# Feed-forward up projection with stationary weights, column-split down projection, residual in PSUM and a closing norm on 128 partitions

**Profile.** The page is one execution under the profiler, slowest core; times in us unless marked ns, Lnnn a source line. Parts: engine busy times, 40 slices in busy tenths (PEclk is TensorE's granted clock), DMA queues, the critical chain, the costliest instruction groups (busy, mean ns, idle before and its releaser), DMA issues.

```text
span 348.1 us, 10560 instructions; the slowest of 8 cores (339.8 to 348.1 us)
## 1 busy us (share of the span) xinstructions
PE 296.4 (85%) x4836; PEld 243.0 (70%) x4836; DVE 145.4 (42%) x298; ACT 130.2 (37%) x239; POOL 13.0 (4%) x43
## 2 busy tenths in 40 slices
PE   7386979999798999777776497977999999999992
PEld 7275868888786988777676497977857668575550
DVE  2354446777686776831463213100524020211215
ACT  3424647668567477501062112111134130321310
POOL 0051000000000000000110000000210000000000
PEclk9997889999998999898998989897888888888886
DMA  7999999999999899991999999999999999999701
GB/s 150 286 354 303 340 328 342 328 334 332 345 336 333 282 298 276 330 336 52 301 311 337 337 330 353 331 328 330 315 281 348 324 352 332 331 344 348 281 2 30
DMA packets 15500, 103.82 MB, mean 298 GB/s; under 512 B 1760, under 2 KB 1888, under 8 KB 3552
## 3 DMA queue, kind: packets, MB, share of 16 engines
q1 hardware_dynamic: 14704, 100.00, 86.8%
q10 hardware_dynamic: 752, 3.15, 3.1%
HBM read 102.88 MB, written 0.26 MB: 296 GB/s over the span
## 4 chain that ended last, share of the span: by engine, by line
PE 79%; issue 9%; DMA 5%; SPq 3%; DVE 2%; ACT 1%; DVEq 0%
PE ps L515 39%; PE ps L726 8%; PE ps L529 7%; PE ps L708 7%; PE ps L530 7%; PE ps L531 7%; DMA ring<-in_stream 5%; PE ps L719 2%; SPq L480 1%; SPq L475 1%; PE ps L606 1%; SPq L486 1%; SPq L470 1%; PE ps L756 1%; DVE stats L1251 0%
## 5 line engine op out<-in xcount | busy, mean ns | idle before, releaser
L515 PE MATMUL ps<-act,ring 128*64 128x68 f32 x1984 | 74.9, 243 | 17.7 <-issue 17.4
L515 PEld LDWEIGHTS ps<-act,ring 128*64 128x64 f32 x1984 | 72.3, 156 | 21.5 <-issue 20.2
L515 PE MATMUL ps<-xw,ring 128*64 128x68 f32 x1536 | 49.0, 225 | 6.1 <-DMA ring<-in_stream 3.8
L515 PEld LDWEIGHTS ps<-xw,ring 128*64 128x64 f32 x1536 | 47.2, 139 | 9.6 <-DMA ring<-in_stream 4.8
L529 PE MATMUL ps<-x_hi,lw_hi 128*128 128x512 f32 x64 | 26.5, 415 | 6.5 <-DVE x_lo L1010 3.7
L530 PE MATMUL ps<-x_lo,lw_hi 128*128 128x512 f32 x64 | 25.9, 405 | 0.0
L531 PE MATMUL ps<-x_hi,lw_lo 128*128 128x512 f32 x64 | 25.8, 403 | 0.0
L708 PE MATMUL ps<-ring,act 128*64 128x512 f32 x88 | 24.2, 699 | 0.0
L1042 DVE SCALAR_TENSOR_TENSOR u<-ps,par,u 128x511 f32<-128x511 f32 (+2 forms) x24 | 18.0, 749 | 13.3 <-ACT u L865 12.7
L726 PE MATMUL ps<-ring,hf 128*64 128x256 f32 (+1 forms) x108 | 20.6, 528 | 0.0
L529 PEld LDWEIGHTS ps<-x_hi,lw_hi 128*128 128x128 f32 x64 | 13.0, 203 | 10.4 <-DVE x_lo L1010 4.6
(11 more groups left out here) (194 smaller groups left out, 437.1 us busy)
## 6 DMA issues: line engine op xcount, KB each, us to landing
ring<-in_stream SPq DMA_DIRECT2D x83, 1024.0 KB, 18.7
more<-in_stream SPq DMA_DIRECT2D x8, 1024.0 KB, 17.3
ring<-in_xt SPq DMA_DIRECT2D x3, 512.0 KB, 10.3
ring<-in_stream SPq DMA_DIRECT2D x2, 512.0 KB, 9.3
ring<-in_gates SPq DMA_DIRECT2D x2, 512.0 KB, 19.0
mem_t<-in_memt ACTq DMA_DIRECT2D x1, 1024.0 KB, 11.2
mem_n<-in_memn ACTq DMA_DIRECT2D x1, 1024.0 KB, 17.8
mask<-in_masks ACTq DMA_DIRECT2D x1, 512.5 KB, 9.2
```

What stands on the lines that cost most here:

```text
L515: ins = mm(o[c:c + COLS], w[:, c:c + COLS], rhs, start=first, stop=last)
```

**Old kernel.**

- time, median of 3 runs: 350.68 us (349.5 to 355.02)
- profiled execution: 350.26 us
- its slowest core, span: core 4, 348.1 us
- spans of cores 0 to 7: 344.7, 342.5, 341.9, 342.4, 348.1, 341.8, 339.8, 343.7 us
- mean granted TensorE clock, cores 0 to 7: 0.888, 0.897, 0.941, 0.955, 0.889, 0.910, 0.951, 0.942
- busy on core 4: TensorE products, weight loads: 296.4 us (85%), 243.0 us (70%)
- busy on core 4: VectorE, ScalarE: 145.4 us (42%), 130.2 us (37%)
- moved by DMA on core 4: 103.82 MB, mean 298 GB/s

**Computes.**

```python
gate = causal_dwconv(x @ w_ffn_gate[l], ffn_conv_w[l]) + ffn_conv_b[l]
ffn = (jax.nn.gelu(gate) * (x @ w_ffn_up[l])) @ w_ffn_down[l]
x = layer_norm(DN_ALPHA * x + ffn, ln3_g[l], ln3_b[l])
```

**Modification.**

- Up: the weight tiles are laid out as those of gate (blocks of 128 x 128), 64 columns of a block are stationary and 64 positions are streamed. The result has channels on the partitions at once; the copy to SBUF, the buffer `up` and the turn are gone, and VectorE multiplies straight from PSUM.
- Down: each of four channel tiles is multiplied for all 1024 output columns, columns 0 to 511 into partitions 0 to 63 and columns 512 to 1023 into partitions 64 to 127, in two banks of 256 columns, so no halves have to be added at the end.
- Residual: eight products with `ALPHA` times the identity start the accumulation of these banks in the first segment.
- Closing norm: on 128 partitions of 512 columns; the statistics of the two halves of a position are joined by two small products with `pair_mean` and `pair_diff`.

```diff
+            def ffn_up(s):
+                if s >= 2:
+                    pe.wait_ge(hf_ready, s - 1)
+                for j in range(SEG):
+                    tile(n_up(s) + j, ps[:, B_U[s % 2], j * OWN:(j + 1) * OWN], x2[:, :, T64])
+
+            def residual():
+                pe.wait_ge(ident_scaled, 1)
+                for k in range(KC):
+                    h, c = k // 4, k % 4
+                    mm(ps[h * OWN:(h + 1) * OWN, B_DN[c // 2], c % 2 * P:(c % 2 + 1) * P], x2[:, k, T64], scaled_ident[:, :],
+                       start=c % 2 == 0, stop=False)
+
+            def down(s, j, i):
+                for h in range(2):
+                    c0 = h * HALF + i * PART
+                    last = mm(ps[h * OWN:(h + 1) * OWN, B_DN[i], 0:PART], hf[:, s % 2, j, :],
+                              at_place("w", n_down(s) + j)[:, c0:c0 + PART], start=False, stop=s == NSEG - 1 and j == SEG - 1)
+                return last
...
             for s in range(NSEG):
-                ffn_gate(s, range(1))
-                if s == 1:
-                    ffn_up_turn(0)
-                ffn_gate(s, range(1, SEG))
+                ffn_gate(s)
+                if s == 0:
+                    residual()
                 ffn_up(s)
-                if s >= RESID_AT and s < RESID_AT + 2:
-                    residual(s - RESID_AT)
                 if s:
-                    ffn_down(s - 1, 0)
-                    ffn_up_turn(s)
-                    ffn_down(s - 1, 2)
+                    ffn_down(s - 1)
             ffn_last_down()
-            for i in range(len(OUT_COLS)):
-                out_sum(i)
+            pe.wait_ge(mv_ready, 1)
+            mm(ps[:, B_STAT, 0:2], pair_mean[:, :], mv[:, :], start=True, stop=True)
+            mm(ps[:, B_STAT, 2:3], pair_diff[:, :], mv[:, 0:1], start=True, stop=True).then_inc(both_done, 1)
...
+            for i in range(2):
                 dve.wait_ge(dn_done, i + 1)
+                v.bn_stats(stats[:, i, :], ps[:, B_DN[i], 0:PART]).then_inc(stats_ready, 1)
+            dve.wait_ge(stats_ready, 2)
+            v.bn_aggr(mv[:, :], stats[:, :, :].rearrange("p h s -> p (h s)")).then_inc(mv_ready, 1)
+            dve.wait_ge(both_done, 1)
+            v.tensor_copy(both[:, :], ps[:, B_STAT, 0:3]).then_inc(both_ready, 1)
+            dve.wait_ge(both_ready, 1)
+            v.scalar_tensor_tensor(var[:, :], both[:, 2:3], both[:, 2:3], both[:, 1:2], ALU.mult, ALU.add).then_inc(var_ready, 1)
...
+            for i in range(2):
+                cols = slice(i * PART, (i + 1) * PART)
+                v.scalar_tensor_tensor(y[:, cols], ps[:, B_DN[i], 0:PART], both[:, 0:1], ln_gain[:, cols], ALU.subtract,
+                                       ALU.mult).then_inc(gain_steps, 1)
...
-        tiles[n_up(s):n_up(s) + SEG] = row_tiles(up[:, f])
+        tiles[n_up(s):n_up(s) + SEG] = column_tiles(up[:, f])
```

More of the change, by code:

```diff
@@ L154 @@
 B_ATT, B_XO = (7, 3), (0, 4)
-B_G, B_U, B_UT = (5, 7), (6, 3), 1
-B_DN, B_OUT = (0, 4, 2), (5, 6, 3)
+B_G, B_U = (5, 7), (6, 3)
+B_DN, B_STAT = (0, 4), 1
 B_SHIFT, B_MEAN, B_VAR, B_LAST = (5, 1), (6, 2), (3, 6), (0, 5)
 FOLD, B_FOLD = 2, (4, 7)
-OUT_COLS = ((0, HALF), (HALF, HALF + 2 * P), (HALF + 2 * P, D))
-STAT = 2 * P
-RESID_AT = 2
+PART = 2 * P
 PREP_STEPS = 25
@@ L198, in build @@
         edge = sb("edge", [P, 1])
-        twice = sb("twice", [P, OWN])
+        pair_mean = sb("pair_mean", [P, P])
+        pair_diff = sb("pair_diff", [P, P])
+        scaled_ident = sb("scaled_ident", [P, P])
         acts = [sb(f"act{i}", [P, KC, WIN]) for i in range(4)]
@@ L206, in build @@
         sq = sb("sq", [P, KC, N66])
-        resid, ln_gain, ln_shift = (tuple(t.rearrange("p k t -> p (k t)")[:, 0:HALF] for t in pair)
-                                    for pair in ((q, att), (x1, pre), (dev, sq)))
+        ln_gain, ln_shift, y = (t.rearrange("p k t -> p (k t)")[:, 0:HALF] for t in (x1, pre, dev))
         with ExitStack() as region:
@@ L262, in t3 @@
                 return region.enter_context(nc.sbuf_tensor(name, list(shape), dt))
-            up = t3("up", [P, 2, SEG * P])
-            dn = up.rearrange("p s c -> p (s c)")
             hf = t3("hf", [P, 2, SEG, OWN])
@@ L268, in build @@
             tap = dev_gain.rearrange("p k t -> p (k t)")[:, 0:2 * SEG * OWN].rearrange("p (i j t) -> p i j t", i=2, t=OWN)
-            stats = t3("stats", [P, D // STAT, 6])
+            stats = t3("stats", [P, 2, 6])
             mv = t3("mv", [P, 2])
+            both = t3("both", [P, 3])
+            var = t3("var", [P, 1])
             std = t3("std", [P, 2])
@@ L373, in build @@
         fg_ready = sem("fg_ready")
-        up_read = sem("up_read")
-        up_turned = sem("up_turned")
         hf_ready = sem("hf_ready")
@@ L378, in build @@
         rows_loaded = sem("rows_loaded")
[L379 to L383, removed]
         stats_ready = sem("stats_ready")
         mv_ready = sem("mv_ready")
+        ident_scaled = sem("ident_scaled")
+        both_done = sem("both_done")
+        both_ready = sem("both_ready")
+        var_ready = sem("var_ready")
         std_ready = sem("std_ready")
@@ L495, in _ @@
             for i in range(2):
-                sp.wait_ge(y_ready, i + 1)
-                sp.dma_start(out[:, i * HALF:(i + 1) * HALF], resid[i][0:OWN, :]).then_inc(out_stored, 16)
+                sp.wait_ge(y_ready, 2)
+                sp.dma_start(out[:, i * HALF:(i + 1) * HALF], y[i * OWN:(i + 1) * OWN, :]).then_inc(out_stored, 16)
             sp.wait_ge(out_stored, 32)
@@ L702, in ffn_up @@
                 if s >= 2:
-                    pe.wait_ge(up_read, s - 1)
+                    pe.wait_ge(hf_ready, s - 1)
                 for j in range(SEG):
-                    n = n_up(s) + j
-                    arrived(n)
+                    tile(n_up(s) + j, ps[:, B_U[s % 2], j * OWN:(j + 1) * OWN], x2[:, :, T64])
[5 more added lines that the diff above has]
+                       start=c % 2 == 0, stop=False)
@@ new lines, in down, with ffn_down @@
+            def down(s, j, i):
[4 more added lines that the diff above has]
+                return last
+            def ffn_down(s):
+                pe.wait_ge(hf_ready, s + 1)
+                for j in range(SEG):
+                    arrived(n_down(s) + j)
@@ L707, in ffn_up @@
                     for i in range(2):
-                        last = mm(ps[i * OWN:(i + 1) * OWN, B_U[s % 2], :], x2[:, 2 * j + i, T64],
-                                  at_place("w", n)[:, i * HALF:(i + 1) * HALF], start=j == 0, stop=j == SEG - 1)
+                        last = down(s, j, i)
                     last.then_inc(tile_done, 1)
[L712 to L734, removed]
-                for i in range(len(OUT_COLS)):
[L736 to L739, removed]
@@ L938, in _ @@
                 for i in range(2):
-                    act.dma_start(halves[i][0:OWN, :], rows[r:r + 1, i * HALF:(i + 1) * HALF].broadcast_to([OWN, HALF])).then_inc(
-                        rows_loaded, 16)
+                    act.dma_start(halves[i * OWN:(i + 1) * OWN, :],
+                                  rows[r:r + 1, i * HALF:(i + 1) * HALF].broadcast_to([OWN, HALF])).then_inc(rows_loaded, 16)
             def read_gate(s):
@@ L957, in read_gate @@
                        bias=col(C_FB, f)).then_inc(cg0_ready, 1)
[L959 to L963, removed]
             def gelu(s):
@@ L969, in _ @@
             for s in range(NSEG):
-                if s == 0:
-                    read_up(s)
                 read_gate(s)
-                if s:
-                    read_up(s)
                 gelu(s)
[L976 to L980, removed]
             fn(scrap[:, :], ident[:, 0:1], ACT.Sqrt)
-            act.wait_ge(mv_ready, 1)
-            fn(std[0:OWN, 0:1], mv[0:OWN, 1:2], ACT.Sqrt, bias=eps[0:OWN, :]).then_inc(std_ready, 1)
+            act.wait_ge(var_ready, 1)
+            fn(std[:, 0:1], var[:, :], ACT.Sqrt, bias=eps[:, :]).then_inc(std_ready, 1)
         @block.vector
@@ L1084, in _ @@
             dve.wait_ge(ident_ready, 2)
-            v.tensor_tensor(twice[:, :], ident[:, 0:OWN], ident[:, OWN:P], ALU.add).then_inc(edge_ready, 1)
             split_x(0)
@@ L1091, in _ @@
             for c in range(KC):
+                if c == 2:
+                    for h in range(2):
+                        t = slice(h * OWN, (h + 1) * OWN)
+                        v.tensor_tensor(pair_mean[:, t], ident[:, 0:OWN], ident[:, OWN:P], ALU.add)
+                        v.tensor_tensor(pair_diff[:, t], ident[:, 0:OWN], ident[:, OWN:P], ALU.subtract)
+                if c == 3:
+                    for m in (pair_mean, pair_diff):
+                        v.tensor_scalar(m[:, :], m[:, :], 0.5, None, ALU.mult)
                 lru_taps(c)
@@ L1212, in hidden @@
                 dve.wait_ge(fg_ready, s + 1)
-                dve.wait_ge(up_turned, s + 1)
+                dve.wait_ge(tile_done, n_up(s) + SEG)
                 if s >= 2:
@@ L1216, in hidden @@
```

(21 more changed lines are left out.)

**Predicted.** The slowest of eight cores sets the time: core 4 would end near 339.7 us, so core 7, waiting for weights, is last at 341.4 us. Adding 2.2 us over the span gives 343.6 us, between 340.5 and 346.5.

**After the run.** The kernel now needs 1.4% more time.

| | before | after |
|---|---|---|
| time, median | 350.61 us (348.32 to 355.02, 5 runs) | 355.15 us (353.96 to 356.71, 5 runs) |
| ratio | | 1.0141, 95% interval 1.0098 to 1.0184 |
| profiled execution | 350.26 us | 353.96 us |
| its slowest core, span | core 4, 348.1 us | core 5, 352.2 us |
| spans of cores 0 to 7 | 339.8 to 348.1 us | 342.5, 349.7, 346.9, 348.2, 346.7, 352.2, 348.8, 349.7 us |

The change made the kernel 1.4% slower. In some executions the cores of one die run at a lower granted clock than the others; the ratios and the times given for the experiments leave those out, and the rows shown for the kernel with up put back come from the other die of such an execution.

What follows compares the result with a forecast made beforehand.

Steps and rivals of the forecast that it cites:

- up was counted as unchanged: Feed-forward part, core 4: up costs 4.2 us per segment; new form streams 64 columns where gate streams 68, in 4.47 us.
- The turn and the copy are gone: Feed-forward part, core 4: the turn, 1.2 us per segment, disappears six times, 7.3 us.
- The tail shrank less than said: Core 4, from last down product to the end: 8.8 us before, estimated 6.4 us after the change.
- The two statistics rows: Closing norm in the tail: statistics take two rows of 0.37 us instead of four.
- 333 and 6.4: Core 4: down ends at 333 us, after last weights near 329 us; with a 6.4 us tail, end near 339.7 us.
- 8.8 less 6.4: Tail gain, put at 2.3 us and applied to core 7, whose end goes from 343.7 to 341.4 us.
- The cores that wait for weights: Cores 2, 3, 6, 7, end of feed-forward: only the tail's 2.3 us is won; core 7 ends at 341.4 us.
- The rival that I named: Up's eightfold weight loads do not hide: up to 2.5 us more in each of six segments, about 356 us; slower 0.04.
- within 2% of before: Whole kernel's time: chance 0.53 for within 2%, beside 0.43 for faster by over 2% and 0.04 for slower.

**Why the prediction was wrong.**

The prediction was 343.6 us, 2% faster; the kernel took 355.15 us, 1.4% slower (ratio 1.0141, interval 1.0098 to 1.0184).

**The main cause.** With stationary weights, up needs 128 records per segment of 512 hidden channels where it needed 16, and TensorE then runs out of instructions. A record is a weight load and a product. Instructions arrive in packets of 16 KB, 256 of them (11,012 instructions, 43 packets), beside the weights, and during the weight stream a packet came about every 7.2 us (276.98 to 327.22 us on the slowest core, seven intervals). A segment now has 128 records of gate, 128 of up and 32 of down: 576 instructions, 2.25 packets, 16.2 us at that distance. Three segments in a row took 47.1 us (from a gate that began at 283.39 to one at 330.53 us), 15.7 us each, while the work in one is 11.1 us (gate and up in 7.58 us, down in 3.5 us, in the last segment, where no gap falls). Before, a segment had 176 to 184 records, 1.4 packets, some 10 us, less than its work of 14.3 us on the slowest core. TensorE's idle time in the feed-forward part was 17.5 us on the slowest core, where it had been 0 on the slowest core before. All 57 gaps of 0.5 us or more on the eight cores ended 0.94 to 1.64 us after a packet of instructions had landed, and they stand at 12 places of the program, 127 or 128 records (one packet) from one to the next. With up alone put back the kernel took 342.3 and 343.5 us; with the same up cut into eight times as many products, nothing else changed, 354.6 and 355.7 us and gaps of 16 us; with half of the feed-forward weight bytes left out and all instructions of the change kept, 330.1 us and 3 us of gaps on the slowest core.

**The step that failed: up was counted as unchanged because it streams as many columns.** As work that nearly held: at a granted clock of 1.00 up takes 3.43 us a segment in the old form and 3.79 us in the new (7.58 us for gate and up, less 3.79 us for gate). As a demand on the supply of instructions it was eight times as much, and the prediction put that at nothing: the measured price is 17.5 us of idle time. The kernel before had the evidence: its page has 17.4 us of idle time put down to issue before the group of column products, all of it outside the feed-forward part on the slowest core. Of the 117 gaps of issue of 0.5 us or more that its eight cores have between 20 and 256 us, 116 end 0.7 to 1.6 us after a packet of instructions. Inside the feed-forward part five cores had one or two such gaps of 0.7 to 2.2 us. The prediction made nothing of them.

The Trainium skill, page "Runtime: NRT & Kernel Launch", section "Instruction fetch mechanics", says that each engine's instructions are refilled in blocks of 16 KiB, 256 instructions, over DMA while the current block executes. The packets here agree: 16,384 bytes and 256 instructions each. The same section says that the cost of crossing a block is mostly hidden; the measurement differs: between 260 and 330 us on the slowest core, 7 of 10 packets came too late for the next product to follow at once, and left gaps of 1.0 to 3.8 us.

**The turn and the copy are gone, as said.** The turn had taken 1.2 us a segment at a granted clock of 0.81. Without it, and with a higher granted clock (0.92 in the stretch instead of 0.81) TensorE's busy time in the feed-forward part fell by 11.6 us. The waits for instructions took all of that and 5.9 us more; the shorter tail gave 1.8 us of it back, and the slowest core's span grew by 4.1 us (348.1 to 352.2).

**The tail shrank less than said.** From the last down product to the end it took 7.0 us instead of 8.8; I had estimated 6.4. The two statistics rows took 0.43 us each, not 0.37, which is 0.1 us of the 0.6. Two sums of the prediction are off by a little: 333 and 6.4 make 339.4 us, not 339.7, and 8.8 less 6.4 is 2.4 us, not 2.3. Neither bears on the outcome.

**The cores that wait for weights.** I expected four cores to wait for the last weights near 330 us and to set the end. In the changed kernel no core waits for weights in the feed-forward part: short of instructions, all eight come to their weights after these have landed. With up alone put back that wait returned on seven of eight cores, 3.0 to 5.3 us for the last load.

**The rival that I named had the time, not the reason.** I gave about 356 us if the eightfold weight loads did not hide, 2.5 us more a segment. They nearly hide: with up in the old form but cut into eight times as many products, its 128 records of 64 columns took 3.74 us, as 128 of 68 columns took 3.78 us in gate, and 0.3 us more than uncut. What does not hide is fetching the instructions. So that 356 us came near to 355.15 us is luck, and so is it that the result lies within 2% of before, to which I had given 0.53: I meant a gain there.

**What the 7 us are made of.** They are no fixed rate of supply: with up alone put back the packets came 9.2 us apart (median) beside the weight stream, because its loop needs fewer instructions. More is learned if the borders between packets are counted off, every 127 or 128 records from the places where gaps stand. In the changed kernel a packet began to move a median 4.4 us after TensorE had passed the border before it (82 borders before 324 us, all cores), moved for 1.0 us, and 1.4 us after its end came the first product behind a gap: 6.8 us together. The 4.4 us were 3.6 us with up alone put back and 2.3 us with half of the feed-forward weight bytes, and on the slowest core of the changed kernel at most 0.5 us once its weights had all arrived (DMA share 0.07). It looks as if a packet is asked for when TensorE enters the one before it, and must come while that one is worked off; this is inferred from the times, not tested. A packet of gate or up alone is worked off in 3.8 us, so it runs out, also in a loop that is short of nothing on average: with up alone put back, one gap of 0.8 to 1.4 us is left on all eight cores, behind a packet that is nearly all gate.

What stays open: where a packet waits during the weight stream. That the wait depends on the traffic is shown by the run with half of the bytes; where in the DMA it arises, the trace does not tell.

**What to carry to other kernels.**

Count instructions beside columns: a rewrite with the same arithmetic in eight times as many products is free only while instructions arrive faster than they are used. In the profile, divide the instructions of the engine by the packets of the instruction queue, take the distance of these packets where the DMA is full (here 256 instructions in 7 us, 27 ns each, against 15 ns for each instruction of a float32 product of 64 columns), and compare it with the work of the new loop. Take that distance where TensorE stops for instructions, since elsewhere it only shows how fast they are used, and compare packet by packet: 128 records of short products are a packet of their own, with 3.8 us of work. Idle time put down to "issue" beside a full weight stream was the sign here that this limit was reached already; that each gap ends shortly after a packet of instructions confirms it.

**What the runs showed of the hardware.**

Two things that I had not expected. The first product after a gap starts 0.94 to 1.64 us after the end of the packet of instructions (57 of 57 gaps in the changed kernel; 43 of 43 in the one with the cut products, 1.14 to 1.59 us), and the gaps stand one packet of instructions apart, at places that the cores share. And the two slowest cores ran the feed-forward part at different granted clocks: 0.81 where TensorE was busy without a pause, 0.92 where it paused for 17.5 us. Part of the waiting may have come back as faster work; no run here tried the clock by itself.
